# First mixers: a bank for each map and head, one score product moved, the triangular inverse on small tiles, two convolutions moved

### What is the reference?

```python
# gated_deltanet, per chunk of 64 tokens and head
lower = einsum('nbhcd,nbhmd->nbhcm', kb, kc) * decay * (1.0 - eye)     # "kk"
t_mat = triangular_solve(eye + lower, eye, left_side=True, lower=True, unit_diagonal=True)
u = t_mat @ (vc * bc)
attn = einsum('nbhcd,nbhmd->nbhcm', qc, kc) * decay                    # "qk"
# diff_attention: two maps for each of 4 heads, head size 32, 256 tokens
scores = einsum('bhqd,bhkd->bhqk', q_blk, kt)
p = softmax(where(allowed, scores, -inf))
o = einsum('bhqk,bhkd->bhqd', p[:, :, 0] - lam * p[:, :, 1], vt)
# mlstm
qk = einsum('nbhcd,nbhmd->nbhcm', qc, kc)                              # "qk_m"
# ssd_mixer
xbc = silu(causal_dwconv(xbc, conv_w) + conv_b)                        # chunks x, b, c
```

### Which lines change?

Four heads of scores and four maps go to a bank each (2 to 5), with two matmuls a head and one VectorE operation on all four. The qk scores are computed between the halves of projection 7, and VectorE's low half of projection 7 is split around the decay product. The second maps are masked between the maxima of the first; the maxima of the second follow the mLSTM weights. ScalarE rounds a half of projection 11 ahead of the first exponentials. In the inverse, all eight matrices go through each level together; level 16 computes only the 16 columns in each 32 that can be nonzero, level 32 uses 32x32 tiles, and VectorE's 32x32-block transpose after level 16 and transposed copies of products at level 32 take the place of TensorE's transposes. Two convolutions of the ssd mixer come later in VectorE's order.

```diff
-            for h in range(2):
-                part(h, 0, all_, ps[:, first + h, 0:SEQ])
-            for h in range(2):
-                part(h, P, high, ps[:, first + h, SEQ:384]).then_inc(T1.done(f"{name}_{h}"), 1)
-            part(2, 0, all_, ps[:, first + 2, 0:SEQ])
-            after(T1, f"{name}_1")
-            part(3, 0, low, ps[:, first, 384:512])
-            part(2, P, high, ps[:, first + 2, SEQ:384]).then_inc(T1.done(f"{name}_2"), 1)
-            part(3, 0, high, ps[:, first + 1, 384:512])
-            after(T1, f"{name}_2")
-            part(3, P, high, ps[:, first + 2, 384:512]).then_inc(T1.done(name), 1)
+            for pair in (0, 2):
+                for h in (pair, pair + 1):
+                    part(h, 0, slice(0, SEQ), ps[:, 2 + h, 0:SEQ])
+                for h in (pair, pair + 1):
+                    last = part(h, P, slice(P, SEQ), ps[:, 2 + h, SEQ:384])
+            last.then_inc(T1.done(name), 1)
...
+        def product_16():
+            for m_ in range(8):
+                c = 2 * P * (m_ % 2)
+                last = nc.tensor.matmul(ps[:, 0, m_ * HALF:(m_ + 1) * HALF].rearrange("p (i n) -> p i n", i=4),
+                                        lT[:, m_ // 2, c:c + P], firsts(x_of(m_, 0)), start=True, stop=True)
+            last.then_inc(inv_p, 1)
+        def update_16():
+            pe.wait_ge(inv_c, 3 * l + 1)
+            for m_ in range(8):
+                last = nc.tensor.matmul(ps[:, 1, m_ * HALF:(m_ + 1) * HALF], x_of(m_, 1), pm[:, m_, 0:HALF], start=True, stop=True)
+            last.then_inc(inv_r, 1)
+        def product_32():
+            pe.wait_ge(inv_x, 3 * l + 1)
+            for m_ in range(8):
+                c = 2 * P * (m_ % 2)
+                for r in (0, 64):
+                    first, second = slice(r, r + 32), slice(r + 32, r + 64)
+                    last = nc.tensor.matmul(ps[second, 2, m_ * 32:(m_ + 1) * 32], lT[first, m_ // 2, c + r + 32:c + r + 64],
+                                            X[first, 0, m_, first], start=True, stop=True, tile_position=(r, r + 32))
+            last.then_inc(inv_p, 1)
+        def update_32():
+            pe.wait_ge(inv_y, l + 1)
+            pe.wait_ge(inv_c, 3 * l + 2)
+            for m_ in range(8):
+                o = slice(m_ * 32, (m_ + 1) * 32)
+                for r in (0, 64):
+                    first, second = slice(r, r + 32), slice(r + 32, r + 64)
+                    last = nc.tensor.matmul(ps[first, 1, o], pm[second, m_, 0:32], X[second, 1, m_, second],
+                                            start=True, stop=True, tile_position=(r + 32, r))
+                    if r == 0:
+                        nc.tensor.matmul(ps[second, 1, o], X[second, 1, m_, second], pm[second, m_, 0:32],
+                                         start=True, stop=True, tile_position=(r + 32, r + 32))
+            last.then_inc(inv_r, 1)
...
+        def maps(c):
+            for j in range(4):
                 part = slice(32 * j, 32 * j + 32)
-                keys = ((0, slice(0, P)), (P, slice(0, SEQ))) if j < 3 else ((0, slice(0, P)), (P, slice(0, P)), (P, slice(P, SEQ)))
-                at = 0
-                if j == 3:
-                    after(T1, f"map{c}2")
...
+                for at, t_, s_ in ((0, 0, slice(0, P)), (P, P, slice(0, SEQ))):
+                    last = nc.tensor.matmul(ps[:, 2 + j, at:at + s_.stop - s_.start], dqk[part, c, t_:t_ + P],
+                                            dqk[part, 2 + c, s_], start=True, stop=True, tile_position=(32 * j, 0))
...
+        def scores_qk():
+            after(V1, "lT")
+            head_scores("qk", cv[:, 2:4, :], cv[:, 0:2, :])
+        project(7, scores_qk)
...
+        def updated_16():
+            v.wait_ge(inv_r, 3 * l + 1)
+            x4 = X[:, 0, :, :].rearrange("p m (i n) -> p m i n", i=4)[:, :, :, 0:BASE]
+            nc.vector.tensor_tensor(x4, x4, ps[:, 1, :].rearrange("p (m i n) -> p m i n", m=8, i=4),
+                                    ALU.subtract).then_inc(inv_x, 1)
+            v.wait_ge(inv_x, 3 * l + 1)
+            nc.vector.transpose(X[:, 1, :, :].rearrange("p m n -> p (m n)"),
+                                X[:, 0, :, :].rearrange("p m n -> p (m n)")).then_inc(inv_y, 1)
...
         lo(10, (0,))
-        maxima(0)
+        maxima(0, (0,))
         masked_maps(1)
+        maxima(0, (1,))
         lo(10, (1,))
-        maxima(1)
         after(G1, "dec_m")
         after(T1, "qk_m")
-        score_product(dT2, 3, dT2).then_inc(V1.done("w_m"), 1)
+        score_product(dT2, dT2).then_inc(V1.done("w_m"), 1)
         lo(11, (0,))
+        maxima(1)
...
         lo(13, (0,))
-        evicted(10)
-        convolve(v, after, range(8, 10), (None, "cb1", "cb2", "conv_b"), None, "tap_b")
-        evicted(11)
-        convolve(v, after, range(10, 12), (None, "cc1", "cc2", "conv_c"), lambda k: step(2) if k == 2 else None, "tap_c")
+        updated_32()
         after(T1, "vt")
...
+        convolve(v, after, range(8, 10), (None, "cb1", "cb2", "conv_b"), None, "tap_b")
         lo(13, (1,))
-        step(3)
+        copied_64()
+        convolve(v, after, range(10, 12), (None, "cc1", "cc2", "conv_c"), None, "tap_c")
         lo(14, (0,))
```

More of the change, by code:

```diff
@@ L53 @@
 HALF = 64
-LEVELS = 3
-TURNS = 2 * LEVELS - 2
 PAD = 3
@@ L1221, in build @@
     ones_set = sem("ones_set")
-    inv_p, inv_c, inv_r, inv_x, inv_t, inv_y = (sem(f"inv_{c}") for c in "pcrxty")
+    inv_p, inv_c, inv_r, inv_x, inv_y = (sem(f"inv_{c}") for c in "pcrxy")
     blocks_out, blocks_back = sem("blocks_out"), sem("blocks_back")
@@ L1233, in build @@
     SOLVE = " ".join(f"pr{r} ad{r}" for r in range(BASE - 2, 0, -1))
-    T1 = steps("mix1_t", "narrow sums rows_n kk_0 kk_1 kk_2 kk qk_0 qk_1 qk_2 qk rope_t rows_a map00 map01 map02 map03 rows_m map10 map11 "
-                         "map12 map13 qk_m_0 qk_m_1 qk_m_2 qk_m o_m trans_d vt rows_s xt_s o_d cb o_s u1 l21 transA u2 o_g transB "
+    T1 = steps("mix1_t", "narrow sums rows_n kk qk rope_t rows_a map0 rows_m map1 "
+                         "qk_m o_m trans_d vt rows_s xt_s o_d cb o_s u1 l21 transA u2 o_g transB "
                          "transC")
@@ L1241, in build @@
                          "sp_l sp dt ld eb1 beta rs dec_g rn rnx bk ai acol kb qn lT aT cv0 cv1 cv2 conv_v tmp_m mf "
-                         "md m0 m1 mt negm mask_d0 dec_m max_d0 nmax_d0 mask_d1 max_d1 nmax_d1 w_m lam0 lam1 "
-                         "denm rden o_m rec_d lam2 coef add_d cx1 cx2 conv_x cb1 cb2 conv_b cc1 cc2 conv_c vb "
+                         "md m0 m1 mt negm mask_d0 dec_m mask_d1 max_d0 nmax_d0 w_m max_d1 nmax_d1 lam0 lam1 "
+                         "denm rden o_m rec_d lam2 coef add_d cx1 cx2 conv_x vb cb1 cb2 conv_b cc1 cc2 conv_c "
                          "gl o_d sums_d mean_d w_s skip rstd_d norm_d gain_d o_s r2 pre_gate sums_sm pair0 pair1 mean_sm "
@@ L1259, in x_of, with firsts @@
         return X[:, transposed, i, :]
-    def half_x(g, z):
-        return X[:, z, 4 * g:4 * g + 4, :].rearrange("p m n -> p (m n)")
+    def firsts(block):
+        return block.rearrange("p (i n) -> p i n", i=4)[:, :, 0:BASE]
     def blocks(buf):
@@ L1345, in head, with head_scores @@
             return slice(64 * (h % 2), 64 * (h % 2) + 64)
-        def head_scores(name, first, kT, qT):
+        def head_scores(name, kT, qT):
             def part(h, t_, s_, o):
                 return nc.tensor.matmul(o, kT[head(h), h // 2, t_:t_ + P], qT[head(h), h // 2, s_], start=True, stop=True)
-            low, high, all_ = slice(0, P), slice(P, SEQ), slice(0, SEQ)
-            for h in range(2):
-                part(h, 0, all_, ps[:, first + h, 0:SEQ])
-            for h in range(2):
-                part(h, P, high, ps[:, first + h, SEQ:384]).then_inc(T1.done(f"{name}_{h}"), 1)
-            part(2, 0, all_, ps[:, first + 2, 0:SEQ])
-            after(T1, f"{name}_1")
-            part(3, 0, low, ps[:, first, 384:512])
-            part(2, P, high, ps[:, first + 2, SEQ:384]).then_inc(T1.done(f"{name}_2"), 1)
-            part(3, 0, high, ps[:, first + 1, 384:512])
-            after(T1, f"{name}_2")
-            part(3, P, high, ps[:, first + 2, 384:512]).then_inc(T1.done(name), 1)
@@ L1368, in product @@
[L1368 to L1374, removed]
-                c = 2 * P * (m_ % 2)
[L1376 to L1381, removed]
-            last.then_inc(inv_p, 1)
[L1383 to L1410, removed]
+            for pair in (0, 2):
[3 more added lines that the diff above has]
+                    last = part(h, P, slice(P, SEQ), ps[:, 2 + h, SEQ:384])
@@ new lines, in product_64, with update_64 @@
+        def product_64():
+            pe.wait_ge(inv_x, 3 * l + 2)
+            for m_ in range(8):
+                c = 2 * P * (m_ % 2)
+                last = nc.tensor.matmul(ps[HALF:P, 0, m_ * HALF:(m_ + 1) * HALF], lT[0:HALF, m_ // 2, c + HALF:c + P],
```

(118 more changed lines are left out.)

### What does the profiler show before the change?

How to read it: one execution, slowest core, us unless ns; L and a number is a source line. 1 busy time by engine, 2 the same in 40 slices (tenths; PEclk the granted TensorE clock), 3 DMA queues, 4 the chain that set the end, 5 groups by cost and what they waited for, 6 DMA issues and landing times.

```text
span 2115.0 us, 33366 instructions
## 1 busy us (share of the span) xinstructions
PE 2084.4 (99%) x12271; PEld 1816.5 (86%) x12282; DVE 1659.2 (78%) x2197; ACT 1195.0 (57%) x1619; POOL 89.0 (4%) x132
## 2 busy tenths in 40 slices
PE   8999999999999999999999999999999999999997
PEld 7888998888888889988888888988888888988886
DVE  6887797888788878878878777877777667877657
ACT  5556566555655565655556546565456455656544
POOL 0000210000000013000000000100000000100000
PEclk9999999999999999999999999999999999999999
DMA  8775432776587644247747765428764545443553
GB/s 321 290 293 186 168 107 80 285 274 255 197 308 278 243 162 135 101 181 299 275 179 295 278 250 216 140 83 321 293 263 162 190 178 218 160 140 140 198 188 149
DMA packets 68341, 448.37 MB, mean 212 GB/s; under 512 B 13600, under 2 KB 16288, under 8 KB 17824
## 3 DMA queue, kind: packets, MB, share of 16 engines
q1 hardware_dynamic: 68256, 447.20, 57.2%
HBM read 444.82 MB, written 2.36 MB: 211 GB/s over the span
## 4 chain that ended last, share of the span: by engine, by line
PE 89%; DVE 5%; ACT 3%; DMA 1%; issue 1%; POOL 0%; SPq 0%; DVEq 0%; ACTq 0%
PE ps L281 28%; PE ps L289 14%; PE ps L426 13%; PE ps L432 7%; PE ps L403 5%; PE ps L310 3%; PE ps L352 1%; PE ps L264 1%; PE ps L270 1%; PE ps L358 1%; PE ps L265 1%; PE ps L353 1%; PE ps L370 1%; PE ps L371 1%; PE ps L375 1%
## 5 line engine op out<-in xcount | busy, mean ns | idle before, releaser
L242 DVE TENSOR_TENSOR w_lo<-raw,w_hi 128x1024 fp32r<-128x1024 f32 x646 | 781.6, 1231 | 233.5 <-ACT w_hi L237 232.8
L237 ACT ACTIVATE w_hi<-raw 128x1024 fp32r<-128x1024 f32 x646 | 667.4, 1050 | 333.6 <-DMA raw<-in_g 128.7
L281 PE MATMUL ps<-hT,w_hi 128*128 128x512 f32 x2688 | 657.0, 391 | 0.3
L281 PEld LDWEIGHTS ps<-hT,w_hi 128*128 128x128 f32 x2688 | 493.1, 188 | 98.1 <-ACT w_hi L237 2.0
L289 PEld LDWEIGHTS ps<-hT,w_lo 128*128 128x128 f32 x2688 | 344.6, 191 | 13.2
L289 PE MATMUL ps<-hT,w_lo 128*128 128x256 f32 x2688 | 348.7, 283 | 0.0
L426 PE MATMUL ps<-w_hi,act_hi 128*128 128x512 f32 x608 | 187.7, 390 | 0.0
L426 PE MATMUL ps<-w_hi,act_lo 128*128 128x512 f32 x608 | 187.3, 389 | 0.0
L2322 DVE SCALAR_TENSOR_TENSOR arena<-arena,cond 128x1024 f32<-128x1024 f32 x144 | 168.5, 1220 | 1.1 <-DMA arena<-in_w_ada 1.1
L432 PE MATMUL ps<-w_lo,act_hi 128*128 128x512 f32 x608 | 162.6, 389 | 0.0
L432 PEld LDWEIGHTS ps<-w_lo,act_hi 128*128 128x128 f32 x608 | 114.1, 188 | 23.8
(11 more groups left out here) (410 smaller groups left out, 2709.5 us busy)
## 6 DMA issues: line engine op xcount, KB each, us to landing
raw<-in_u SPq DMA_DIRECT2D x88, 1024.0 KB, 4.9
raw<-in_d SPq DMA_DIRECT2D x88, 1024.0 KB, 6.9
raw<-in_g SPq DMA_DIRECT2D x87, 1024.0 KB, 4.9
arena<-in_w_ada SPq DMA_DIRECT2D x48, 1536.0 KB, 7.6
raw<-in_w_in SPq DMA_DIRECT2D x54, 1024.0 KB, 4.9
raw<-in_w_out SPq DMA_DIRECT2D x16, 1024.0 KB, 4.9
rows<-in_rows SPq DMA_DIRECT2D x12, 1024.0 KB, 9.0
arena<-in_con SPq DMA_DIRECT2D x1, 1344.0 KB, 11.0
```

Source lines behind the costliest of these rows:

```text
L237: nc.scalar.activation(hi_of(B, j)[:, 0:width], raw[:, slot, half * UNIT:half * UNIT + width], ACT.Copy).then_inc(unit_hi, 1)
L242: nc.vector.tensor_tensor(lo_of(B, j)[:, 0:width], raw[:, slot, half * UNIT:half * UNIT + width], hi_of(B, j)[:, 0:width].bitcast(F32), AL ...
L281: last = nc.tensor.matmul(o, h_[:, k, c], hT[:, :, 4 * half + k, :], start=(half == k == 0), stop=stop and k == 3)
```

### How long did it take before?

| what | value |
|---|---|
| time, median of 3 | 2116.28 us (2116.19 to 2116.59) |
| the profiled execution | 2117.29 us, its span 2115.0 us |
| TensorE busy | 2084.4 us, 99% |
| VectorE busy | 1659.2 us, 78% |
| ScalarE busy | 1195.0 us, 57% |
| GpSimd busy | 89.0 us, 4% |
| granted TensorE clock | 0.998 |

### Did it help?

About level: a run takes 0.33% more time than it did.

The changed kernel takes 2123.69 us (median of 7, 2123.28 to 2125.18) against 2116.72 us for the kernel before in the same runs (2116.19 to 2118.26). The ratio is 1.0033, with a 95% interval of 1.0024 to 1.0042: slower by about 7 us, where 6 us less was forecast. The span of its profiled execution (2124.15 us) is 2122.4 us, against 2115.0 us before.

A forecast was written before the change was run, and what follows sets the result against it. TensorE was taken to bound the kernel; 2.2 us a layer ahead of the inverse and 0.9 us in it, over two layers, gave 6 us less: 2110.5 us, range 2106 to 2115.5 us.

The forecast's parts named there:

- TensorE bounds the span, so the time moves by what leaves its stream: Whole kernel: TensorE busy 2084.4 of 2115.0 us, so time moves by work leaving its stream, less any new wait.
- the sum: Both layers: 2 x (2.2 + 0.9) = 6 us saved, from work ahead of the inverse and in the inverse.
- 3.2 us a layer are saved ahead of the inverse: Ahead of the inverse: shorter maps, earlier mLSTM scores and fewer score matmuls save about 3.2 us a layer.
- the terms listed for it: Ahead of the inverse, per layer: maps 0.8 us twice, mLSTM scores 0.65 us, three score products some 0.25 us each.
- The solved blocks land near 283.4 us as before, so 1 us a layer is given back: First product of the inverse: TensorE arrives near 282 us, blocks near 283.4; 1 us wait leaves 2.2 us a layer.
- the 1 us that had been taken: Wait for the solved blocks at the inverse's first product, forecast at 1 us a layer.
- The strongest way to end slower: Inverse: small records pace at 0.11 us, costing 8.9 instead of 4.4 us a layer; about 2119 us; slower by over 0.2%: 0.05.
- 4.4 us had been estimated for all eighty: Inverse: eighty records of 32x32 tiles in alternating row groups, estimated at 0.055 us each, 4.4 us in all.
- 0.9 us had been forecast: Inverse: 3.6 us of matmuls and 1.8 us of transposes go, small matmuls cost 4.4 us; net about 1 us a layer.
- The longer chain on VectorE fits in the slack: Inverse: the transpose on VectorE lengthens its chain by some 0.5 us, inside the slack.

### Why was the prediction wrong?

The main cause: the change delays a 1 MB weight load that stands, in SyncE's order, ahead of the first of the transfers that feed the inverse (two writes of 256 KB). The solved blocks then come so late that TensorE idles 4.0 and 3.8 us, and with each idle its granted clock falls to 0.50, half of full speed (1.2 for 2.4 GHz), for some 13.6 us. With the wait filled by useless matmuls the kernel took 2112.45 us instead of 2123.69 us: about 11 us of the loss are the clock. With the blocks' transfers issued ahead of that load it took 2107.75 us, 0.9955 of the kernel before. With only the second low half of projection 7 moved behind the decay product, and nothing else of the change, the kernel before went from 2116.51 to 2126.14 us.

Point by point:

- *TensorE bounds the span, so the time moves by what leaves its stream.* Right for the work, but the slower clock behind a wait was put at nothing: the sum took every remaining record at full clock. Some 13.6 us at half clock cost 6 us a layer: from the first product to the transposes at the mixer's end the first layer takes 52.2 us, and 46.3 us (333.11 - 286.85) with the wait filled.
- *3.2 us a layer are saved ahead of the inverse.* Close, in part by luck (the terms listed for it come to 3.0 us, and more was saved, less a wait that was not foreseen): TensorE arrives at 282.66 us instead of 285.48 us, 2.8 us earlier, although a new wait of 0.7 us for VectorE's low half stands in it. That wait follows a VectorE operation of 2.63 us on 128x8 elements, beside GpSimd's mask, which the late blocks put there. With the blocks' transfers moved ahead the same operation took 0.17 us, the wait was gone, and TensorE arrived at 281.62 us, 3.9 us earlier than before the change (the operation in the changed kernel, then in that one):

```profile
277.63 2.63 DVE L1948 TENSOR_SCALAR arena<-arena 128x8 f32<-128x8 f32 x1
```

```profile
277.86 0.17 DVE L1948 TENSOR_SCALAR arena<-arena 128x8 f32<-128x8 f32 x1
```

- *The solved blocks land near 283.4 us as before, so 1 us a layer is given back.* This is the step that failed. It held the blocks' time fixed, though the change touches what that time hangs on: the order of VectorE's work decides when SyncE may issue the load in front of the blocks. The load went out at 253.72 us instead of 251.28 us, the blocks' writes right behind it took 6.3 us instead of 4.0 us to land (medians), and the last reads were issued 3.6 us later. The wait was 4 us. With the transfers moved ahead, the writes went out at 252.21 us instead of 253.76 us and landed in 2.8 us, and the waits were 0.38 and 1.16 us, about the 1 us that had been taken.
- *The strongest way to end slower is that 32x32 records pace like full ones.* It did not happen. The first thirty-two such records take 0.76 us (304.82 to 305.58) and the other forty-eight 0.63 us (309.91 to 310.54), where 4.4 us had been estimated for all eighty, 0.055 us each, which no row had shown. The inverse and the rest behind the first product gave 3.0 us a layer (49.2 against 46.3 us with the wait filled), where 0.9 us had been forecast. The Trainium skill, "TensorE: Matmul & The Clock Gate", Part 1, says that start-to-start of matmuls does not go below about 25 ns however small they are. This trace does not bear that out for 32x32 tiles in alternating places of the array: the forty-eight records start within 0.51 us (309.91 to 310.42), 11 ns apart, or 22 ns for each fp32 matmul of two records. The measured figure decides here.
- *The longer chain on VectorE fits in the slack.* Mostly: the block transpose took 1.25 us, and the weight loads of the transposes after it waited 0.2 us in each layer; with the blocks early, the transposes waited 1.0 us once. Further on, TensorE waited 0.55 us for VectorE at a group of values' products and 0.26 us for ScalarE just ahead of it, in each layer, where the kernel before had no wait; which of the moves made these two is not shown.

First layer, in sum: 2.8 us and 3.0 us won, 4.0 us lost to the wait and 6.0 us to the clock, 4.2 us net. That is the delay measured at the mixer's end (338.89 against 334.72 us). The second layer adds 3.8 us (891.54 - 883.55 - 4.17). The span grew by 7.4 us, so some 0.6 us came back behind the second mixer; no row here says where.

How much of the larger landing time is the 1 MB ahead in the same queue, and how much other traffic, no run separates; that the writes land in 2.8 us with the load issued only afterwards, in 4.0 us with the load 1.5 us ahead of them, and in 6.3 us right behind it, fits the first. The Trainium skill, "DMA: Bandwidth & Descriptors", section on queues, rings and completion order, says that on each DMA engine the descriptors of one issuing engine are consumed in ring order; the three landing times fit that.

### What carries over to other kernels?

Where the change moves work on one engine, follow the counters that other engines wait on, DMA issuers above all: a load held up by half a projection can stand in front of a smaller transfer on which a long chain hangs. Here the solved blocks had 2 us of slack; a transfer with so little is part of the critical path for any change that brings its reader 3 us forward. Price a new wait on TensorE with the slower clock behind it, not with its own length alone.

### What did the runs show of the hardware?

- A wait of 4.0 us went with some 13.6 us at half the granted clock (it fell before the wait was over), one of 2.18 us with about 10 us, and one of 1.16 us with about 7 us (0.95 in the stretch of 1 us from 827 us, 0.63 in that from 834 us; it fell some 2 us after TensorE had gone on). A wait of 0.38 us, and one of 2.42 us in the profiled execution of the kernel with only the moved low half, were followed by none. So the length of a wait alone did not settle it here, and what else does was not tried.
- Busy time hides it: TensorE reads as fully busy at half clock, with 20 or 21 records in 4 us instead of 36 to 38.
- A VectorE operation on 128x8 elements took 0.17 us in some places and 2.63 or 2.91 us where a GpSimd operation on 128x1024 elements (2.37 or 2.38 us) ran beside it; both times it ended within 0.05 us of that operation's end.
- Records of 32x32 fp32 tiles in alternating places of the array started 11 ns apart.
